# Differential attention on one core: cached-key products in pairs, the first maximum ahead of the mix, squares and head scaling on ScalarE

## The edit

The cached-key products of both maps are issued together, in the two halves of the array's rows, at the head of the second map's scores; the first raises the signal of the first map, and the last of the latent products that of the second. VectorE takes the first maximum of step n+2 before the mix of step n+1, and the second behind it. The squares of a step's rows move from VectorE to ScalarE. The scaling of a finished head moves from GpSimd (one instruction) to ScalarE (eight, four in each of two steps), and the turn of the finished head moves from the next head's step 2 to its step 4.

```diff
@@ -490,7 +490,7 @@
             return all(n != jobs[j][0] for n, _, _ in jobs[j + 1:])
 
         steps = [(h, q) for h in range(AH) for q in range(8)]
-        head_step = 2
+        head_step = 4
         tev_of, head_tev, tot = [], [], 0
         for h, q in steps:
             tot += 3
@@ -832,9 +832,7 @@
                     ch(tt(w, w, x, ALU.mult))
                     ch(nc.gpsimd.tensor_scalar(w, w, -0.5, 1.5, ALU.mult, ALU.add))
                     ch(tt(y, w, y, ALU.mult))
-                r = y.rearrange("p (t o) -> p t o", o=1).to_broadcast([P, 8, P])
-                tt(ohs[h % 2], ohs[h % 2], r, ALU.mult).then_inc(s("a.on"), 1)
-                pool.wait_ge(*at("a.on", h + 1))
+                pool.sem_inc(s("a.root"), 1)
 
             roots = Chain(pool, "pool.roots")
             for h in range(2, AH):
@@ -1530,13 +1528,17 @@
                     pe.wait_ge(*at(f"a.sw{h % 2}", 64 * (h // 2 + 1)))
                     near, far = slice(64 * m, 64 * m + 64), slice(64 - 64 * m, 128 - 64 * m)
                     own, other = qTa[near, h, q * P:(q + 1) * P], qTs[h % 2][far, q * P:(q + 1) * P]
+                    if m:
+                        mm(ps[:, 2, 0:P], qTa[far, h, q * P:(q + 1) * P], ckT[far, h, :],
+                           start=True, stop=True, tile_position=(0, 0)).then_inc(s("a.s"), 1)
+                        mm(ps[:, 5, 0:P], own, ckT[near, h, :], start=True, stop=True, tile_position=(64, 0))
                     for c in (0, 256):
                         mm(ps[:, 3 * m, c:c + 256], own, kTa[near, h, c:c + 256],
                            start=True, stop=True, tile_position=(64 * m, 0))
-                        mm(ps[:, 3 * m + 1, c:c + 256], other, kTs[h % 2][far, c:c + 256],
-                           start=True, stop=True, tile_position=(64 - 64 * m, 0))
-                    mm(ps[:, 3 * m + 2, 0:P], own, ckT[near, h, :],
-                       start=True, stop=True, tile_position=(64 * m, 0)).then_inc(s("a.s"), 1)
+                        i = mm(ps[:, 3 * m + 1, c:c + 256], other, kTs[h % 2][far, c:c + 256],
+                               start=True, stop=True, tile_position=(64 - 64 * m, 0))
+                    if m:
+                        i.then_inc(s("a.s"), 1)
 
                 def turn(src, before, nt, first=True, ninth=True, oev=None):
 
@@ -1996,6 +1998,15 @@
                         act.wait_ge(*at("a.t", before + g + 1))
                         A(dst(512 * g, w), ps[:, 6 + g % 2, 0:w], ACT.Copy, **kw).then_inc(s("a.tev"), 1)
 
+                def scaled(h, tiles):
+
+                    act.wait_ge(*at("a.root", h + 1))
+                    o = ohs[h % 2]
+                    for t in tiles:
+                        i = A(o[:, t, :], o[:, t, :], ACT.Copy, scale=gstf[:, 60 + t:61 + t])
+                    if tiles[-1] == 7:
+                        i.then_inc(s("a.on"), 1)
+
                 exps(0)
                 exps(1)
                 done = 0
@@ -2006,10 +2017,17 @@
                     done = tev_of[n]
                     if n + 2 < len(steps):
                         exps(n + 2)
+                    act.wait_ge(*at("a.oev", n + 1))
+                    if q == 0 and h:
+                        act.wait_ge(*at("a.var", h))
+                    A(junk2, ohs[h % 2][:, q, :], ACT.Square, accum_out=gstf[:, 36 + q:37 + q]).then_inc(s("a.sq"), 1)
+                    if q in (head_step - 2, head_step - 1) and h:
+                        scaled(h - 1, range(4 * (q - head_step + 2), 4 * (q - head_step + 2) + 4))
                     if q == head_step and h:
                         evacuate(lambda o, w: yTv[:, h - 1, o:o + w], done, 8, scale=lamc[:, 6:7])
                         done = head_tev[h - 1]
                 gate_rows(1)
+                scaled(AH - 1, range(8))
                 evacuate(lambda o, w: yTv[:, AH - 1, o:o + w], done, 8, scale=lamc[:, 6:7])
 
 
@@ -2759,11 +2777,11 @@
                    ).then_inc(s("a.con"), 1)
 
             def attention():
-                def maxima(n):
+                def maxima(n, maps=range(2)):
                     h, q = steps[n]
                     w = NT
                     c = (n % 4) * 8
-                    for m in range(2):
+                    for m in maps:
                         dve.wait_ge(*at("a.s", 2 * n + m + 1))
                         nc.vector.tensor_reduce(gstf[:, c + 2 + m:c + 3 + m], bank(3 * m, 3)[:, 0:w], AX.X, ALU.max,
                                                 negate=True).then_inc(s("a.nm"), 1)
@@ -2783,10 +2801,12 @@
                 maxima(1)
                 mix(0)
                 for n, (h, q) in enumerate(steps):
+                    if n + 2 < len(steps):
+                        maxima(n + 2, (0,))
                     if n + 1 < len(steps):
                         mix(n + 1)
                     if n + 2 < len(steps):
-                        maxima(n + 2)
+                        maxima(n + 2, (1,))
                     if n + 3 == len(steps):
                         dve.sem_inc(s("m1.big_free"), 1)
                     dve.wait_ge(*at("a.pv", n + 1))
@@ -2796,8 +2816,8 @@
                     r = (n % 4) * 8 + 6
                     ts(o[:, q, :], ps[:, 7, 0:P], gstf[:, r:r + 1], None, ALU.mult).then_inc(s("a.oev"), 1)
                     dve.wait_ge(*at("a.oev", n + 1))
-                    ch(stt(junk2, o[:, q, :], 1.0, o[:, q, :], ALU.mult, ALU.mult, accum_out=gstf[:, 36 + q:37 + q]))
                     if q == 7:
+                        dve.wait_ge(*at("a.sq", n + 1))
                         if h:
                             dve.wait_ge(*at("a.on", h))
                         ch(ts(gstf[:, 48:56], gstf[:, 36:44], 1.0 / P, EPS, ALU.mult, ALU.add))
```

## What the kernel has to compute

```python
def diff_attention(q, k, v, lam):
...
        s = jnp.einsum("bqhmd,bkhmd->bhmqk", qi, k).astype(jnp.float32) * scale
        p = jax.nn.softmax(s, axis=-1)
        a = p[:, :, 0] - lam * p[:, :, 1]
        return jnp.einsum("bhqk,bkhe->bqhe", a.astype(v.dtype), v)
...
def diff_output(o, subln_g, lam_init, w_out):
    B, L = o.shape[:2]
    o = rms_norm(o, subln_g) * (1.0 - lam_init)
    return o.reshape(B, L, D_MODEL).astype(w_out.dtype) @ w_out
...
    keys = jnp.concatenate([ck.reshape(B, Lc, DIFF_HEADS, 2, DIFF_HEAD_DIM).astype(k.dtype), k], axis=1)
    vals = jnp.concatenate([cv.astype(v.dtype), v], axis=1)
    o = diff_attention(q, keys, vals, lam)
```

## Baseline

| what | us |
|---|---|
| median of 3 runs | 3648.76 |
| the profiled execution's own time | 3646.32 |
| its span in the profile | 3644.5 |
| PE busy over the span | 3431.3 (94%) |
| DVE busy over the span | 1967.9 (54%) |
| ACT busy over the span | 800.1 (22%) |
| POOL busy over the span | 603.8 (17%) |

### Its profile

The page is one execution under the profiler, slowest core; times in us unless marked ns, Lnnn a source line. Parts: engine busy times, 40 slices in busy tenths (PEclk is TensorE's granted clock), DMA queues, the critical chain, the costliest instruction groups (busy, mean ns, idle before and its releaser), DMA issues. The chain is left out here.

```text
span 3644.5 us, 53056 instructions
## 1 busy us (share of the span) xinstructions
PE 3431.3 (94%) x21752; PEld 2713.4 (74%) x21752; DVE 1967.9 (54%) x4472; ACT 800.1 (22%) x1867; POOL 603.8 (17%) x714
## 2 busy tenths in 40 slices
PE   6999999888979999999989999999997999999995
PEld 2347554776459999999955446888844999999995
DVE  5653364896355445555323674888724555444442
ACT  2121200221121111111131004666612111111112
POOL 0120000031002222222200000111110122222221
PEclk9999999999979999999999999999998999999998
DMA  9840120423328888889840112000122688888885
GB/s 362 324 163 24 46 98 26 165 83 141 121 79 302 294 291 290 291 294 308 278 140 24 46 46 64 18 19 19 50 108 101 208 306 295 292 297 309 294 283 202
DMA packets 296244, 647.28 MB, mean 178 GB/s; under 512 B 12333, under 2 KB 28097, under 8 KB 294338
## 3 DMA queue, kind: packets, MB, share of 16 engines
q1 hardware_dynamic: 244546, 508.14, 38.3%
q0 software_dynamic: 51456, 135.75, 12.8%
HBM read 580.53 MB, written 57.02 MB: 175 GB/s over the span
## 5 line engine op out<-in xcount | busy, mean ns | idle before, releaser
L1429 PE MATMUL ps<-big,ring 128*128 128x144 f32 x8192 | 1029.3, 287 | 4.9 <-ACT big L1904 4.9
L1429 PEld LDWEIGHTS ps<-big,ring 128*128 128x128 f32 x8192 | 1012.9, 190 | 13.4 <-issue 12.7
L1453 PE MATMUL ps<-big,ring 128*128 128x144 f32 x4096 | 508.3, 286 | 0.0
L1453 PEld LDWEIGHTS ps<-big,ring 128*128 128x128 f32 x4096 | 504.6, 190 | 0.0
L2700 DVE TENSOR_TENSOR big<-big,ps 128x144 f32<-128x144 f32 x256 | 77.9, 304 | 431.6 <-ACT big L1917 428.1
L1917 ACT ACTIVATE big<-ps 128x144 f32<-128x144 f32 x256 | 74.5, 291 | 955.3 <-PE ps L1429 955.3
L1288 PE MATMUL ps<-ring,yT 128*128 128x512 f32 x576 | 252.9, 596 | 7.8 <-DVE yT L2470 3.5
L1042 PE MATMUL ps<-ring 128*128 128x512 f32 x576 | 250.2, 592 | 0.0
L782 POOL DMA_INDIRECT x_res<-big,yT x120 | 189.2, 1577 | 328.1 <-DVE big L2671 300.7
L1288 PEld LDWEIGHTS ps<-ring,yT 128*128 128x128 f32 x576 | 108.4, 191 | 138.9 <-issue 130.1
L743 POOL DMA_INDIRECT big<-x_gathered,yT x120 | 117.9, 983 | 553.7 <-issue 396.4
(11 more groups left out here) (465 smaller groups left out, 4549.7 us busy)
## 6 DMA issues: line engine op xcount, KB each, us to landing
ring<-in_moe_wg SPq DMA_DIRECT2D x64, 2048.0 KB, 10.1
ring<-in_moe_wu SPq DMA_DIRECT2D x64, 2048.0 KB, 13.2
ring<-in_moe_wd SPq DMA_DIRECT2D x64, 2048.0 KB, 11.3
ring<-in_w_mod SPq DMA_DIRECT2D x24, 2048.0 KB, 18.5
big<-aff_t POOLq DMA_DIRECT2D x30, 512.0 KB, 4.1
ring<-in_w_in_even SPq DMA_DIRECT2D x7, 2048.0 KB, 8.2
ring<-in_w_in_odd SPq DMA_DIRECT2D x6, 2048.0 KB, 7.8
big<-x_res POOLq DMA_DIRECT2D x24, 512.0 KB, 8.1
```

The lines of the kernel that those rows point to most:

```text
L1429: last_mm = mm(ps[:, 3 + f % 2, g * CAP:(g + 1) * CAP], w[u - n0][:, k, c * P:(c + 1) * P], xsT[b][:, k, :], start=k == 0, stop=k == DK - 1)
L1453: last_mm = mm(ps[:, 5 + d % 2, 0:CAP], w[4 + d // 4][:, k, (d % 4) * P:(d % 4 + 1) * P], hid[:, k, :], start=k == 0, stop=k == DK - 1)
```

## Forecast, written ahead of the run

A TensorE-VectorE ring was taken to bound the attention step at 6.5 to 6.65 us against 5.85: 42 to 51 us over 64 steps, plus 2 to 3 at heads' ends; 3648.8 + 48 is about 3697 us, range 3680 to 3713.

## Measured

Run time went up by 1.2%.

The changed kernel takes 3691.76 us, the median of 4 runs (3686.48 to 3692.07), against 3648.75 us in the same session: a ratio of 1.0115, 95% interval 1.0097 to 1.0132. It is slower by 43 us. The profiled execution took 3686.48 us with a span of 3684.7 us.

The account below looks back on a forecast made before the run.

Parts of the forecast that it names:

- the ring: Latent attention: VectorE and TensorE wait on each other through eviction, transposes, cached pair and first maximum; 6.5 to 6.65 us a step.
- VectorE's work 4.75: VectorE's share of a step: two maxima 2.61 us, mix 1.79, output eviction 0.35, together 4.75 us.
- the turns 1.02: TensorE's eight transposes, which wait for the previous step's output eviction, until the second score half begins: 1.02 us.
- the cached pair 0.5 to 0.6: The paired cached-key products in the second score half, with an estimated weight load in front: 0.5 to 0.6 us.
- hand-overs 0.2 to 0.3: Semaphores and gaps between the engines in a step, estimated at 0.2 to 0.3 us.
- the 42 to 51 us forecast: Loss over 64 attention steps, each 0.65 to 0.8 us longer than 5.85 us: 42 to 51 us.
- VectorE's wait for ScalarE's last square of a head: At each head's end VectorE waits for ACT's last square: some 0.3 us, 2 to 3 us in all.
- The later head turn: The extra turn of a finished head, moved two steps later, was taken as costing the same.
- the forecast of 48 us: Total loss, passed whole from the attention to the program's end: 3648.8 + 48, about 3697 us.
- TensorE set the pace before: In the attention before the change, TensorE sets the 5.85 us step: busy 48.54 of 50 us, VectorE 42.06.
- the strongest way to the other side: Slack absorbs VectorE's wait, TensorE keeps the pace, 64 times 0.38 us go: 3624 us; chance of faster 0.05.
- The moves to ScalarE: ACT gets a square per step and eight scalings per head in the attention, claimed to lie in slack.

## Afterwards

### Why the prediction was right

The prediction was slower, 3697 us in a range of 3680 to 3713, and 3691.76 us was measured (ratio to before 1.0115, interval 1.0097 to 1.0132).

**The main cause.** The change does two things that fit badly together. It raises the first map's signal only with the cached pair, which opens the second score half of a step and so stands behind the eight turns (transposes) in TensorE's queue. And it puts the first maximum, which waits for that signal, ahead of the mix, where VectorE has nothing else to do meanwhile. VectorE so waits 1.73 us in a plain step (118.6 us over the attention, in 56 waits), and the step grows from 5.85 to 6.39 us. It grows by less than the wait, because VectorE lost the square and had been idle for about 0.9 us of a step before (an estimate from its 42.06 busy us of 50). Each half alone is harmless: with the pairing undone and the order kept the kernel took 3646.38 us (0.9987 of before), with the order undone and the pairing kept 3649.61 us (0.9995). The forecast's core held: the two engines wait on each other in a ring, a closed chain in which each step's work on one engine starts only behind the other's.

**The sum.** The forecast put the ring at 6.5 to 6.65 us: VectorE's work 4.75, the turns 1.02, the cached pair 0.5 to 0.6, hand-overs 0.2 to 0.3. Measured were 4.66 of work, 0.10 from the eviction to the turns, 1.04 from the turns to the pair and 0.59 from the pair to the maximum, 6.39. The hand-overs were sized too large, since the pair's 0.59 already includes the last one, and the work by 0.09. So the longer steps cost less than the 42 to 51 us forecast: about 61 full steps at 0.54 give 33 of the 38.4 us that the attention lost in the trace. VectorE's wait for ScalarE's last square of a head, put at 2 to 3 us in all, made the step at a head's end 0.2 us longer (6.57 to 6.59 against 6.39), about 1.3 us. The later head turn cost the same, as forecast: 2.9 us over plain steps (6.71 and 8.93 us) against 2.7 to 2.9. In all, the seven heads' ends and turns added 21.7 us against 20.9 before, of which 1.6 fell in one step at a lower clock. The rest was not in the forecast: the stretch from the first score product to the first eviction was 1.5 us longer (17.9 against 16.3), and the last two steps 2.8 us (6.99 and 5.15 us against 4.63 and 4.68), of which some 1.8 lie in a lower clock (last section).

**The term that was missing.** Nothing was put down for the last head. ScalarE scales its eight tiles only behind two copies for the gate, and TensorE stands 3.02 us for it before it turns that head; GpSimd had done that scaling early before. The timeline of the changed kernel, L1276 and L1876 the gate, L2006 the scaling, L1550 the turn:

```profile
2700.59 1.95 PE L1276 MATMUL ps<-ident_sb,modc 128*128 128x128 f32 x16
...
2702.57 0.60 ACT L1876 ACTIVATE misc<-ps 128x512 f32<-128x512 f32 x1 [0.30 <-PE ps L1276]
2703.06 2.43 ACT L2006 ACTIVATE hT<-hT,gst 128x128 f32<-128x128 f32 x8
2705.55 1.97 PE L1550 MATMUL ps<-ident_sb,hT 128*128 128x128 f32 x8 [3.02 <-ACT hT L2006]
```

It makes most of the 3.9 us between the last eviction and that head's projection; most of the rest is the turn itself, 1.97 us at a lower clock. The oversized step and the missing terms have opposite signs, so that the forecast of 48 us came within 5 us of the measured 43 is partly luck.

**What was overlooked: a second ring of the same length.** The prediction closed the ring through the eviction and the turns. The cached pair also writes a bank of the second map, so it waits for the second exponentials of the step before, and these for the second maximum: maximum, exponential, pair, first maximum, mix, maximum is the same 6.39 us. In the changed kernel this second ring is the one whose wait ends last: in 48 steps the pair's weight load waits for the exponential, 10.4 us in all. Either ring alone gives nearly the whole loss. With the first map's cached product taken out of the pair and put ahead of that wait, only the forecast ring was left; the step was 6.35 us and the time 3690.64 us. With the eviction put ahead of the second maximum the step grew to 6.81 us and TensorE was seen to wait 1.09 us for the exponential; less the 0.39 us of the eviction that is 6.42 us for the second ring. That the ring left out of the forecast is only 0.04 us longer than the one in it is luck too. That the loss goes when both are opened without moving the signal was not shown: with both edits the kernel took 3744.0 us, since the eviction then waits 1.16 us for the value product and closes a third ring.

**What was wrong: TensorE set the pace before.** The forecast read it from 48.54 busy us of 50. TensorE is one limit: with the pairing undone and the maximum ahead of the mix it was busy for 49.50 of 50 us at 5.85 us a step, and VectorE waited for it. VectorE and ScalarE are another of the same length: with the products paired and the order of before, mix, two maxima and the second exponential made 5.86 us without a gap, and TensorE's saved 0.4 us came to nothing. This ring stands in the trace of the kernel before as well, where L1989 is the second exponential and L2776 opens the mix:

```profile
2387.34 1.21 ACT L1989 ACTIVATE hT<-ps,gst 128x1152 f32<-128x1152 f32 x1
...
2388.74 0.17 DVE L2776 RECIPROCAL gst<-gst 128x2 f32<-128x2 f32 x1 [0.24 <-ACT hT L1989]
```

From the mix at 2382.89 it is 1.79 us to the maxima, 2.66 to this exponential and 1.40 to the next mix, 5.85 together. The 3624 us named as the strongest way to the other side, at which TensorE keeps the pace and the pairing pays, was therefore not in reach by the pairing alone. "Perfetto Trace Analysis" of the Trainium skill, section "Identifying the Most-Contended Engine", says that matmul busy time is a poor measure of how close TensorE is to its limit, as matmuls are pipelined. The traces agree: with the order undone the matmuls still show 48.23 of 50 us busy while the step hangs on the other two engines; the weight loads show the difference, 38.68 against 42.39 before.

**The moves to ScalarE.** That they lie in slack held for the plain step, which stayed at 5.85 us with squares, scalings and the later head turn alone; that kernel took 3648.66 us (0.999, interval 0.9981 to 1.0). Its trace shows that the moves are not free but even out: a head's end and turn add 1.9 us instead of 2.7 to 2.9, and TensorE waits 3.02 us for the last head.

### What to carry to other kernels

Before an instruction is moved to the front of an in-order engine, follow its signal back to where it is raised: if that place stands behind something that waits for the same engine's last instruction, the two engines take turns instead of overlapping. A signal that two products now share inherits the waits of both, here the exponentials that free the second map's banks. A step can have two limits of equal length, and then shortening one gains nothing; a ring without a gap, added up link by link, shows the one that the busy share hides.

### What the runs showed of the hardware

In the changed kernel's profiled execution TensorE's granted clock fell for some microseconds at two places, in the last steps of the attention and at the turn of the last head. Busy time in short stretches there (PE, PEld, DVE, ACT, POOL, PEclk, DMA share, GB/s) and the value product in the first, from the timeline:

```profile
2666.00:2669.50 3.50, 3.08 (x15) 2.78 (x14) 0.35 (x1) 0.00 (x1) 0.00 (x0) 0.50 1.02 392
...
2704.90:2708.20 3.30, 1.97 (x8) 1.57 (x8) 0.00 (x0) 1.93 (x5) 0.00 (x0) 0.50 0.00 0
```

```profile
2664.87 3.78 PE L1583 MATMUL ps<-big,hT 128*128 128x128 f32 x16
```

A clock of 0.50 is the lower of the two levels, 1.2 GHz, and the sixteen matmuls took 3.78 us against 1.95 in a step at the full clock. Shortly before, TensorE had stood idle for 1.73 us ahead of the turns at 2662.57 and for 0.75 us ahead of the ninth. At the second place it had stood idle for 3.02 us, and the eight turns took 1.97 us against 1.09 in the kernels that kept the full clock there. In the kernel before, the corresponding stretch (2634 to 2640 us) has a clock of 1.00, but it had a stretch at the lower clock inside the attention, behind an idle time of 1.67 us:

```profile
2357.20:2360.40 3.20, 3.20 (x16) 2.60 (x16) 2.89 (x3) 1.19 (x2) 0.00 (x0) 0.50 0.00 0
```

One of its steps took 7.87 us there, against 6.24 in the same step of other heads. So the lower clock cost the profiled execution of the changed kernel some 1.8 and 0.9 us and that of the kernel before some 1.6 us, and explains little of the difference. Whether the other executions have the same dips was not seen, and that the idle times are their cause is not shown.
